# Two views of the expert tables in HBM: casting rows of a block in another order

**Profile.** How to read it: one execution, slowest core, us unless ns; L and a number is a source line. 1 busy time by engine, 2 the same in 40 slices (tenths; PEclk the granted TensorE clock), 3 DMA queues, 4 the chain that set the end, 5 groups by cost and what they waited for, 6 DMA issues and landing times.

```text
span 3034.6 us, 46982 instructions; the slowest of 8 cores (2945.2 to 3034.6 us)
## 1 busy us (share of the span) xinstructions
PE 2471.0 (81%) x13701; PEld 1205.6 (40%) x13701; DVE 1662.3 (55%) x4789; ACT 900.2 (30%) x1696; POOL 1229.2 (41%) x1137
## 2 busy tenths in 40 slices
PE   3683577777505767878998999999899899999998
PEld 2441233333203433434444444444444444444443
DVE  2363688888505578768547776727786531111111
ACT  2441233333204513323323333323333331211111
POOL 3441255545400005526635356453654533333332
PEclk9896788888757988989999999999999999999999
DMA  9657869898897777987677766676776666866662
GB/s 212 206 79 128 139 114 162 158 156 143 156 121 227 221 202 196 231 214 225 203 221 249 220 212 196 212 236 205 249 234 204 196 203 208 256 186 178 199 201 84
DMA packets 382037, 579.75 MB, mean 191 GB/s; under 512 B 14048, under 2 KB 282080, under 8 KB 367328
## 3 DMA queue, kind: packets, MB, share of 16 engines
q1 hardware_dynamic: 374256, 504.84, 53.9%
q0 software_dynamic: 7536, 71.91, 19.2%
HBM read 543.75 MB, written 171.97 MB: 236 GB/s over the span
## 4 chain that ended last, share of the span: by engine, by line
PE 54%; DMA 13%; POOL 11%; DVE 8%; issue 7%; another core or an unknown queue 3%; SPq 1%; ACT 1%; DVEq 0%; POOLq 0%; ACTq 0%
PE pb L524 23%; PE pb L557 22%; POOL DW L748 4%; PE pb L509 3%; DMA VT<-uvb 3%; DMA scs<-SCS 2%; PE pr L1300 2%; DMA h1s<-XT 2%; POOL DW L731 2%; DMA SC<-scs 2%; PE pr L1231 1%; POOL DW L738 1%; PE pr L1108 1%; POOL AT L483 1%
## 5 line engine op out<-in xcount | busy, mean ns | idle before, releaser
L483 POOL TENSOR_TENSOR AT<-AT,GT 128x512 bf16<-128x512 bf16 x480 | 613.5, 1281 | 1240.6 <-ACT AT L590 1238.8
L557 PE MATMUL pb<-VT,AT 128*128 128x512 bf16 x4096 | 976.4, 382 | 52.4 <-DMA VT<-uvb 21.0
L524 PE MATMUL pb<-XNP,UT 128*128 128x512 bf16 x4096 | 988.4, 385 | 0.0
L557 PEld LDWEIGHTS pb<-VT,AT 128*128 128x128 bf16 x4096 | 403.4, 99 | 547.6 <-issue 76.0
L656 DVE TENSOR_TENSOR ACC<-pb,ACC 128x512 f32<-128x512 f32 x256 | 176.0, 687 | 793.0 <-PE pb L557 756.0
L524 PEld LDWEIGHTS pb<-XNP,UT 128*128 128x128 bf16 x4096 | 391.2, 99 | 420.5 <-issue 24.6
L590 ACT ACTIVATE AT<-pb 128x512 bf16<-128x512 f32 x512 | 305.7, 597 | 850.9 <-PE pb L524 850.4
L581 ACT ACTIVATE GST<-pb 128x512 bf16<-128x512 f32 x512 | 291.1, 596 | 638.2 <-PE pb L509 512.7
L509 PE MATMUL pb<-OH 128*128 128x128 bf16 x2048 | 193.0, 227 | 198.6 <-ACT GST L581 135.7
L637 DVE TENSOR_TENSOR OH<-IOT,IDXT 128x2048 bf16<-128x2048 bf16 x128 | 179.6, 1403 | 214.0 <-ACT IDXT L574 113.9
L509 PEld LDWEIGHTS pb<-OH 128*128 128x128 bf16 x2048 | 150.3, 100 | 290.5 <-issue 215.4
(11 more groups left out here) (172 smaller groups left out, 2091.7 us busy)
## 6 DMA issues: line engine op xcount, KB each, us to landing
UT<-uvb SPq DMA_DIRECT2D x256, 512.0 KB, 6.3
VT<-uvb SPq DMA_DIRECT2D x64, 2048.0 KB, 13.4
uvb<-uv POOLq DMA_DIRECT2D x64, 1024.0 KB, 23.9
gates<-GST SPq DMA_DIRECT2D x64, 1024.0 KB, 7.9
GT<-gates SPq DMA_DIRECT2D x64, 1024.0 KB, 7.7
XT<-xs SPq DMA_DIRECT2D x32, 512.0 KB, 5.2
scs<-SCS SPq DMA_DIRECT2D x16, 1024.0 KB, 23.5
SC<-scs SPq DMA_DIRECT2D x16, 1024.0 KB, 11.1
```

The costliest lines, as they stand in the source:

```text
L483: g.tensor_tensor(out=a_v, in0=a_v, in1=GT[gg % NG][:, 0:n // 32, (i % 8) * 32:(i % 8) * 32 + 32], op=ALU.mult).then_inc(a_ok, 1)
L524: mm = t.matmul(HB[i % 2][:, 0:n], lhsT=UT[k % NU][:, i % 2, kc * 128:(kc + 1) * 128], rhs=XNP[p % 2][:, 0:PASSES[p], kc * 128:(kc + 1) * ...
L557: mm = t.matmul(VB[out_n % 3][:], lhsT=AT[sv % 2][:, x, blk * 128:(blk + 1) * 128], rhs=VT[w % NV][:, x, :], start=(x == 0), stop=(x == 15))
```

**Old kernel.**

- time, median of 3 runs: 3025.44 us (3016.45 to 3027.66)
- the profiled execution: 3036.18 us
- its span, slowest core (6): 3034.6 us; the others 2945.2 to 3025.1
- PE / DVE / POOL / ACT busy: 81% / 55% / 41% / 30%
- chain that ended last: PE 54%, DMA 13%, POOL 11%, DVE 8%, issue 7%
- software queue (q0): 7536 packets, 71.91 MB, 19.2% of 16 DMA engines
- SyncE's queue (q1): 374256 packets, 504.84 MB, 53.9%

**Computes.**

```python
q = jnp.matmul(xt, wq).reshape(T, H, 2, PEER_DQ // 2)
scores = jnp.einsum('thpc,hpkc->thpk', q, subkeys)
half_s, half_i = lax.top_k(scores, K)          # K = 16 of 128, twice per head
top_s, pos = lax.top_k(cand_s, K)              # 16 of the 256 sums
gates = jax.nn.softmax(top_s, axis=-1)
...
ue = u_tab[ib]                                 # u_tab, v_tab: (16384, 1024)
hcur = jnp.einsum('thkd,td->thk', ue, xb)
a = gb * jax.nn.gelu(hcur, approximate=False)
return jnp.einsum('thk,thkd->td', a, v_tab[ib])
```

**Patch.** Both views are changed alike. Each cast still covers the same 256 rows of `uv` and `uvb`, so the waits between casts and table loads stay as they are. Before, a partition index stood for two adjacent rows read as one run, and the whole block of 256 rows was one contiguous run on both sides. After, the index p runs over rows, r over two halves of the block 128 rows apart, and a row is cut into its u half and its v half (h), with r inside h; no two runs of 1024 elements that follow each other in that order are adjacent in memory. A run of 1024 elements is 4 KB read and 2 KB written, 512 of them in a cast.

```diff
-    uv_v = uv_d.rearrange("(n p r) d -> n p (r d)", p=128, r=2)
-    uvb_v = uvb_d.rearrange("(n p r) d -> n p (r d)", p=128, r=2)
+    uv_v = uv_d.rearrange("(n r p) (h d) -> n p h r d", p=128, r=2, h=2)
+    uvb_v = uvb_d.rearrange("(n r p) (h d) -> n p h r d", p=128, r=2, h=2)
```

**Effect.** New time over old: 0.9908, so faster.

| | before | after |
|---|---|---|
| time of undisturbed executions (before: without the profiled one) | 3016.45 to 3027.66 us | 2993.95 to 2998.19 us |
| ratio, 95% interval | | 0.9908 [0.9881, 0.9934] |
| profiled execution, its span | 3036.18, 3034.6 us (core 6) | 2998.19, 2996.6 us (core 1) |
| PE busy | 2471.0 us | 2481.9 us |

The kernel became 0.9% faster, about 28 us, where 150 us had been forecast.

A forecast was written before the change was run, and what follows sets the result against it. While casts run, the prediction took the kernel to be bound by its own small DMAs, waiting behind long cast packets. Terms of 60, 60 and 30 us made 150 off 3025: about 2875 us, 2800 to 2975 at 8 in 10.

The forecast's parts named there:

- three terms of its sum: 60 us off the 120 us stretch at 820 to 940 us, 60 from 205 to 820, 30 from 940 to 1420.
- The DMA engines take packets from the two queues in turn, and a cast's packet would take a tenth of 3.2 us: While casts run, each SyncE packet waits out a 3.2 us cast packet; a 1024-element run should take about a tenth.
- Stores would land in 10 to 20 us for that reason: At 820 to 940 us, 1 MB stores of gates that took 51.2 us should land in 10 to 20 us.
- No loss of rate: Casts keep their rate: their bytes are the same, and the WQG load, cast in same-size runs, landed in 17.2 us.
- 60 us off the start of the expert part, where TensorE stood idle for 93 us: In the 120 us stretch from 820 to 940 us, 93 us of idleness fall to about 30, so 60 off.
- 60 us from 205 to 820 us: Waits on scs, h1s, SC and XT, 32% of the chain (about 200 us), should halve; 60 counted, GpSimd and VectorE close behind.
- 30 us from 940 to 1420 us: VT, GT and gates hold 28% of the chain, about 134 us; partly bytes, so 30 us off.
- The rest unchanged: After casts end at about 1330 us, the span of 1,600 us of nearly solid matmul stays as it is.

**Why the prediction was wrong.**

The main cause of what was measured: the new order shortens one thing that the kernel waits for, the round trip of the first blocks of scores through HBM (out as `scs<-SCS`, back as `SC<-scs`) between 205 and 411 us. VectorE's wait for them fell there from 66.3 to 24.4 us on the slowest core, and the kernel came 39 us ahead in its profile (30 in the median of the cores) and kept that lead to the end. With only the first 17 of the 64 casts in the new order the kernel took 2986 to 3000 us, all of the gain; with only the other 47, 3029 and 3032 us, none of it. The forecast of 2875 us was five times too much gain, on three terms of its sum.

- *The DMA engines take packets from the two queues in turn, and a cast's packet would take a tenth of 3.2 us.* The turns are right: where both queues were full they moved 49 and 46 packets in 10 us before, 338 and 338 after. The tenth came out for a wrong reason. From the DMA views of 205 to 820 us before (2128 packets of the software queue, 61.6%) and 205 to 785 us after (23541, 70.5%) the mean packet took 2.85 us and then 0.28 us, but a third of the packets of before are small ones. A packet of 32 KB took 4.9 us, where 16 of them had the engines to themselves (215 to 221 us, 81.5%), so one of a sixteenth of its bytes took a seventeenth of its time. The 3.2 us of the forecast were the mean over both kinds. The Trainium skill, in "DMA: Bandwidth & Descriptors", section "Queues, rings and completion order", says that each DMA engine goes round between its queues and switches at packet boundaries; the near equal counts agree, where a packet of the profile (here one run of 32 or of 2 KB) is taken for the unit.
- *Stores would land in 10 to 20 us for that reason.* Right for the stores of scores (the first 38.3 us and then 15.8, the median 23.5 and then 17.9), not for the others: stores of gates at the start of the expert part took 51.2 us and then 30.5, `h1s` 17.0 and then 16.8, and the small `xnts` stores rose from 5.9 to 13.4. The engines' share rose from 74 and 87% to 98%, so a transfer seldom finds them free any more. That this is what holds those stores was not tried by itself.
- *No loss of rate.* Nearly right. A MB of cast output cost 0.616 x 615 x 16 / 46.14 = 131 us of one engine before and 0.705 x 580 x 16 / 46.74 = 140 after, 6.5% more. A MB of SyncE's queue cost 49 and then 60 us by the same sum (20.9% and 41.62 MB, 26.7% and 41.28 MB): packets take longer while both queues are served, which is part of the 98%. The Trainium skill, in "DMA: Bandwidth & Descriptors", section "Specifications", puts the smallest run for full rate at 512 B; these runs of 2 KB are above it, and the 6.5% is what the trace shows.
- *60 us off the start of the expert part, where TensorE stood idle for 93 us.* This step failed outright: nothing came off. It took idleness behind long packets for latency, when it was throughput. Nine casts hold all sixteen engines for 84 to 86 us there in either order. A store that lands sooner meets the same casts again with the next one: the trace has four waits there, 117 us, for the two of before, and a `VT` load of 1 KB packets, turn by turn, moved 0.46 MB in 10 us. Moving six of the nine casts away cut ScalarE's wait for the stores from 100.7 to 37.4 us with short packets and from 97.0 to 39.7 with long ones, and the times by about 40 and 33 us.
- *60 us from 205 to 820 us.* Mis-sized: 35 us, all before 411 us. From 411 to 820 us the stretch took 409 us before and 413 after, though `h1s<-XT` (up to 45 us at once) and `scs<-SCS` held 11.1% and 7.8% of its chain, and neither is among the first twelve lines of the chain after. The traces show engines at work beside these waits: during the longest, VectorE was busy for 40 of 46 us. During VectorE's wait for the scores, TensorE, VectorE and GpSimd did nothing for 26 us. No run takes one of the other waits away by itself.
- *30 us from 940 to 1420 us.* None that shows. The lead was 34.0 us at the decode that starts at 1147 us in the kernel before and 39.2 at the one at 1756, and with only the last 47 casts in the new order the time did not fall.
- *The rest unchanged.* Right: from the decode at 1755.70 us to the end 1278.9 us, after it 1280.1.

**What to carry to other kernels.**

When a transfer waits behind another queue, first sum what that queue holds of all engines in the stretch. Here shorter packets only shifted who waits where the engines were full (92% at the start of the expert part), while moving bulk work out of the stretch took 33 to 40 us off. They paid where a single round trip was waited for with TensorE, VectorE and GpSimd idle, in a stretch where the DMA engines were 74% busy. A share of the chain of waits is an upper bound: look for each wait whether the engines that everyone follows are busy beside it.

**What the runs showed of the hardware.**

The first store of scores, issued beside casts, did not take its turn at once, even with short packets. Issued at 215.40 us in the changed kernel, it moved nothing for 6 us, in which the DMA view in slices of 3 us has only casts (215 to 218 and 218 to 221 us), 153 packets each; in the next slice it has 53 packets of its own against 96:

```profile
q0 software_dynamic: 153, 0.31, 101.0%
...
q0 software_dynamic: 153, 0.31, 94.7%
...
q0 software_dynamic: 96, 0.20, 50.2%
q1 hardware_dynamic: 53, 0.43, 48.1%
```

306 packets are 19 on each engine. In the kernel before the same store, issued at 214.19 us, had its first packets between 221 and 224 us. A store of gates of the same 1 MB, issued just before 930 us in the kernel before, when the casts had landed, took 4.9 us to land. So 6 us or more passed before the first packet with either length of cast packets; whether other stores wait so was not looked at, and why was not tried.

GpSimd's own instruction for a cast rose from 500 to 882 ns (median of 64). Those instructions hold 1.4% of the chain from 205 to 785 us in the changed kernel, about 8 us; whether they cost time was not tried.
